# Tokens dealt anew to eight cores: one row of 264 per core, one halo, and the sample tokens' convolution on GpSimd

**Profiler page.** The page is one execution under the profiler, slowest core; times in us unless marked ns, Lnnn a source line. Parts: engine busy times, 40 slices in busy tenths (PEclk is TensorE's granted clock), DMA queues, the critical chain, the costliest instruction groups (busy, mean ns, idle before and its releaser), DMA issues.

```text
span 350.0 us, 6759 instructions; the slowest of 8 cores (347.2 to 350.0 us)
## 1 busy us (share of the span) xinstructions
PE 335.1 (96%) x2586; PEld 328.9 (94%) x2586; DVE 275.9 (79%) x415; ACT 209.6 (60%) x359; POOL 51.6 (15%) x57
## 2 busy tenths in 40 slices
PE   5899999999999999999999999999999999999990
PEld 5799878999999999999999999999999999999990
DVE  1667989998876987769988998999988567887434
ACT  2774357354543878777668688888874647655100
POOL 0001522133331100000002100000000002463003
PEclk9699999999999999999999999999999999999996
DMA  6998533554444565555555565555554545553003
GB/s 119 350 303 262 186 121 121 180 172 144 168 137 164 182 193 181 184 180 175 185 174 173 184 195 186 186 181 184 179 181 170 170 161 182 180 182 120 2 0 125
DMA packets 18208, 59.66 MB, mean 170 GB/s; under 512 B 1984, under 2 KB 3392, under 8 KB 18176
## 3 DMA queue, kind: packets, MB, share of 16 engines
q1 hardware_dynamic: 17600, 58.19, 51.0%
q10 hardware_dynamic: 576, 1.05, 1.2%
HBM read 57.83 MB, written 1.40 MB: 169 GB/s over the span
## 4 chain that ended last, share of the span: by engine, by line
PE 91%; DVE 4%; DMA 2%; issue 0%; DVEq 0%; POOL 0%; ACT 0%; SPq 0%
PE acc L1086 83%; PE acc L1104 3%; DMA xa<-in_x_t 2%; DVE xs L820 1%; DVE w_lo L638 1%; PE acc L1067 1%; PE acc L1122 1%; PE acc L1118 1%; PE acc L1049 1%; PE acc L1140 0%; PE acc L1056 0%; DVE h_lo L826 0%; PE acc L1030 0%; PE acc L1040 0%; PE acc L1065 0%
## 5 line engine op out<-in xcount | busy, mean ns | idle before, releaser
L1086 PE MATMUL acc<-h_hi,w_hi 128*128 128x264 f32 (+2 forms) x544 | 155.9, 287 | 0.0
L1086 PE MATMUL acc<-h_hi,w_lo 128*128 128x264 f32 (+2 forms) x544 | 155.3, 285 | 0.0
L1086 PE MATMUL acc<-h_lo,w_hi 128*128 128x264 f32 (+2 forms) x544 | 155.1, 285 | 0.0
L638 DVE TENSOR_TENSOR w_lo<-w_raw,w_hi 128x1024 fp32r<-128x1024 f32 x102 | 128.2, 1264 | 12.0 <-ACT w_hi L482 3.4
L482 ACT ACTIVATE w_hi<-w_raw 128x1024 fp32r<-128x1024 f32 x102 | 107.3, 1056 | 31.0 <-DMA w_raw<-in_w_all 27.5
L1086 PEld LDWEIGHTS acc<-h_lo,w_hi 128*128 128x128 f32 x544 | 102.4, 188 | 0.1
L1086 PEld LDWEIGHTS acc<-h_hi,w_hi 128*128 128x128 f32 x544 | 102.3, 188 | 0.1
L1086 PEld LDWEIGHTS acc<-h_hi,w_lo 128*128 128x128 f32 x544 | 102.3, 188 | 0.0
L516 ACT ACTIVATE tap<-glu,col 128x256 f32<-128x256 f32 x120 | 51.2, 499 | 1.5 <-issue 0.4
L732 DVE TENSOR_TENSOR acc<-acc,tap 128x1024 f32<-128x1024 f32 x29 | 35.6, 1228 | 3.6 <-ACT tap L516 2.2
L1086 PE MATMUL acc<-out_hi,w_lo 128*128 128x264 f32 x128 | 36.3, 284 | 0.0
(11 more groups left out here) (152 smaller groups left out, 410.5 us busy)
## 6 DMA issues: line engine op xcount, KB each, us to landing
w_raw<-in_w_all SPq DMA_DIRECT2D x102, 512.0 KB, 3.4
w_raw<-in_w_all ACTq DMA_DIRECT2D x4, 256.0 KB, 9.2
xa<-in_x_t SPq DMA_DIRECT2D x3, 325.0 KB, 10.7
out_y_t<-xa SPq DMA_DIRECT2D x3, 264.0 KB, 2.5
lnv<-in_lnv_rows SPq DMA_DIRECT2D x1, 512.0 KB, 10.4
col<-in_cols SPq DMA_DIRECT2D x1, 370.0 KB, 12.6
xa<-in_x_t SPq DMA_DIRECT2D x2, 162.5 KB, 7.2
bsx<-in_bs_rows SPq DMA_DIRECT2D x1, 272.0 KB, 9.1
```

What stands on the lines that cost most here:

```text
L638: dve.tensor_tensor(w_lo[s][:, :], w_raw[s][:, :], f(w_hi[s]), ALU.subtract).then_inc(w_lo_done, 1)
L1086: ins = pe.matmul(bank(key, n), wt[s][:, wk], part[:, k, c0:c0 + n], start=(k == 0 and m == 0), stop=(k == nk - 1 and m == 2))
```

**Timings so far.**

| what | before |
|---|---|
| time, median of 3 runs | 351.5 us (351.31 to 351.82) |
| the profiled execution's own time | 351.76 us |
| its span on the slowest core | 350.0 us (all cores: 347.2 to 350.0) |
| TensorE products, busy | 335.1 us (96%) |
| VectorE busy | 275.9 us (79%) |
| ScalarE busy | 209.6 us (60%) |
| GpSimd busy | 51.6 us (15%) |
| chain that ended last | PE 91%, DVE 4%, DMA 2% |
| weight split on VectorE (L638), 102 times | 128.2 us, 1264 ns each |
| tap additions on VectorE (L732), 29 times | 35.6 us, 1228 ns each |
| bytes moved by DMA | 59.66 MB, 170 GB/s |

**Computes.**

```python
h = rmsnorm(x, g_pre)
proj = h @ w_in                       # 1024 -> 12*512 + 4*1024
a_u, a_v, a_z, b_a, b_b, b_z, c_x, c_z, d_b, d_c, d_x, d_z, gate_logits = split(proj)
v_n = layernorm(a_v)                  # whole chunks of 128 tokens are mixed (the 64 sample tokens: one of 64)
out_a = a_u * (tril(w_s) @ v_n + b_s) * silu(a_z)
glu = b_a * sigmoid(b_b)
ext_b = concat([conv_state, glu])     # state: 30 rows, zeros for the prompt
out_b = silu(layernorm(causal_depthwise(ext_b, 31 taps) + bias)) * silu(b_z)
ext_c = concat([pool_state, c_x])     # state: 15 rows
out_c = (multiscale_pool(ext_c) @ pool_w) * pool_scale * silu(c_z)
ext_d = concat([short_state, d_c * d_x])   # state: 2 rows
out_d = d_b * causal_depthwise(ext_d, 3 taps) * silu(d_z)
merged = sum(sigmoid(gate_logits[n] + b_gate[n]) * (out[n] @ w_branch[n]) for n in range(4))
x = x + rmsnorm(merged @ w_out, g_post)
# returned too: v_n of the sample tokens, the last 30, 15 and 2 rows of ext_b, ext_c, ext_d of both sequences
```

**Modification.** The 2112 tokens are taken as one sequence and dealt 264 in a row per core, so that the last core has 200 prompt tokens and all 64 sample tokens, and the others prompt tokens alone. Ahead of its own tokens each core takes 56 earlier ones: the furthest that any core must go back to the start of a chunk of 128. x then has 320 columns and no separate sample chunk. The first eight units have 294 columns instead of 324, CX 280 instead of 294, DC and DX 266 instead of 268. On every core columns 200 to 263 are treated as a second segment; its halo is copied from the tokens ahead of it, times `keep` (1, on the last core 0), plus the state. The mixing matrices and masks are laid out by the host for each core: a product over 264 output columns, one over 128 and one over 64 for each head, added up in PSUM. The convolution of segment A (200 tokens) stays as it was, that of segment B (64 tokens) goes to GpSimd, one tap per unit.

```diff
-PT = SEQ // NCORES
-ST = DEC // NCORES
-W = ST + PT
-OWN = 2 * CH
-NB = OWN + W
-NH = NB + DEC
-CHUNKS = PT // P
+W = (SEQ + DEC) // NCORES
+SA, SB = W - DEC, DEC
+BACK = max(W * c % P for c in range(NCORES))
+OWN = BACK
+NH = BACK + W
+NB = CH + W
+AHEAD = OWN - CH
+CHUNKS = 2
+MIXES = [(1, 0, W), (0, 0, P), (2, SA, W)]
+MIX_AT = [0, W, W + P]
+MIX_W = W + P + SB
...
-FIRST = {"BB": 0, "BA": 0, "CX": OWN - 2 * PH, "DC": OWN - 2 * SH, "DX": OWN - 2 * SH}
+FIRST = {"CX": OWN - PH - PH % 2, "DC": OWN - SH, "DX": OWN - SH}
...
-SAMPLE_AT = AT["G", 1, 4]
+SECOND_STEPS = [u for u, (n, ph, i) in enumerate(UNITS) if (n in ("G", "BR") and ph < 2) or n in ("DC", "DX", "DB")][:CK]
...
-    xa, xc = sb("xa", [P, KT, 1 + NB]), sb("xc", [P, KT, DEC])
+    xa = sb("xa", [P, KT, 1 + NH])
...
+    def second_halo(h):
+        return slice(SA, SA + h), slice(SA + h, SA + 2 * h)
...
     # SyncE
-        sp.dma_start(xc[:, :, :], xc_t[:, :, :]).then_inc(x_chunk_loaded, 16)
...
+            if u == EARLY - 1 + SLOTS:
+                sp.dma_start(ws, ws_t).then_inc(ws_loaded, 16)
...
     # GpSimd
+        def second_tap(t):
+
+            def product(t, out):
+                at = CH + SA + t
+                return pool.tensor_tensor(out, glu[:, :, at:at + SB], taps_w[:, :, t:t + 1].to_broadcast([P, CT, SB]), ALU.mult)
+
+            if t == 0:
+                pool.wait_ge(glu_ready, 1)
+                product(0, conv_b[:, :, :])
+                product(1, prod_b[:, 1, :, :])
+                return
+            if t + 1 < CK:
+                product(t + 1, prod_b[:, (t + 1) % 3, :, :])
+            pool.drain()
+            pool.tensor_tensor(conv_b[:, :, :], conv_b[:, :, :], prod_b[:, t % 3, :, :], ALU.add)
+            if t == CK - 1:
+                pool.drain()
+                pool.tensor_tensor(cb[:, :, SEG_B], conv_b[:, :, :], conv_bias.unsqueeze(2).to_broadcast([P, CT, SB]),
+                                   ALU.add).then_inc(second_conv_done, 1)
...
-            if (name, i) == ("V", 1):
-
-                pool.wait_ge(const_loaded, 16 * len(CONSTS))
-                pool.tensor_tensor(ws[:, :, :], ws[:, :, :], mask[:, :].unsqueeze(1).to_broadcast([P, CT, P]), ALU.mult)
-                pool.tensor_tensor(ws8[:, :, :], ws8[:, :, :], mask8[:, :].unsqueeze(1).to_broadcast([DEC, CT, ST]), ALU.mult)
-                pool.drain().then_inc(mask_done, 1)
...
             if (name, i) == ("V", KT // 2 - 1):
                 inverse_root("V", v_rstd[:, :], v_in[:, :])
+                pool.wait_ge(const_loaded, 16 * len(CONSTS))
+                pool.wait_ge(ws_loaded, 16)
+                for c in range(CT):
+                    pool.tensor_tensor(ws[:, c, :], ws[:, c, :], mask[:, :], ALU.mult).then_inc(mask_done, 1)
             if name == "CX":
 
                 pool.wait_ge(cx_copied, i + 1)
-                pool.tensor_tensor(cx[:, i, 0:PH], cx[:, i, 0:PH], halo_c[:, i, :], ALU.add).then_inc(cx_ready, 1)
+                _, to = second_halo(PH)
+                pool.tensor_tensor(cx[:, i, to], cx[:, i, to], halo_c[:, i, :], ALU.add).then_inc(cx_ready, 1)
...
     # ScalarE
-                    at = ST + CH + t
                     for c in range(CT):
-                        ins = act.activation(tap[:, t % 2, c, :], glu[:, c, at:at + PT], ACT.Copy, scale=c1("conv_w", c * CK + t))
+                        ins = act.activation(tap[:, t % 2, c, :], glu[:, c, t:t + SA], ACT.Copy, scale=c1("conv_w", c * CK + t))
...
     # VectorE
                 dve.wait_ge(tap_ready, t)
-                dst = cb[:, :, OWN_P] if t == CK - 1 else conv_ps
+                dst = cb[:, :, SEG_A] if t == CK - 1 else conv_ps
                 dve.tensor_tensor(dst, conv_ps, tap[:, t % 2, :, :], ALU.add).then_inc(tap_used, 1)
...
-        dve.tensor_tensor(xs[:, :, chunk], xc[:, :, :], xa[:, :, 0:1].to_broadcast([P, KT, DEC]), ALU.mult)
-        dve.drain()
-        dve.tensor_tensor(xs[:, :, chunk], xs[:, :, chunk], r_bc[:, chunk].unsqueeze(1).to_broadcast([P, KT, DEC]), ALU.mult)
-        dve.drain().then_inc(xs_chunk_ready, 1)
         LOWS = {3: 6, 7: 7}
         for k in range(KT):
-            dve.scalar_tensor_tensor(xs[:, k, own], x[:, k, :], xa[:, k, 0:1], r_bc[:, own], ALU.mult,
+            dve.scalar_tensor_tensor(xs[:, k, :], x[:, k, :], xa[:, k, 0:1], r_bc, ALU.mult,
                                      ALU.mult).then_inc(xs_ready, 1)
...
     # TensorE
-            pe.wait_ge(mask_done, 1)
+            pe.wait_ge(mask_done, c + 1)
             pe.wait_ge(vn_ready, 1)
             out, head = bank(f"X{c}"), slice(c * P, (c + 1) * P)
-            pe.matmul(out[:, OWN_S], v_n[0:DEC, CHUNKS, head], ws8[:, c, :], start=True, stop=True)
-            for t in range(CHUNKS):
-                ins = pe.matmul(out[:, ST + t * P:ST + (t + 1) * P], v_n[:, t, head], ws[:, c, :], start=True, stop=True)
+            for n, ((t, a, b), at_) in enumerate(zip(MIXES, MIX_AT)):
+                m = P if t < CHUNKS else DEC
+                ins = pe.matmul(out[:, a:b], v_n[0:m, t, head], ws[0:m, c, at_:at_ + b - a], start=(n == 0), stop=(n == 2))
```

More of the change, by code:

```diff
@@ L37 @@
 EPS = 1e-6
-PT = SEQ // NCORES
-ST = DEC // NCORES
-W = ST + PT
-OWN = 2 * CH
-NB = OWN + W
-NH = NB + DEC
-CHUNKS = PT // P
+W = (SEQ + DEC) // NCORES
[6 more added lines that the diff above has]
+CHUNKS = 2
+assert NH == CHUNKS * P + DEC and W * NCORES == SEQ + DEC and BACK >= CH
+MIXES = [(1, 0, W), (0, 0, P), (2, SA, W)]
+MIX_AT = [0, W, W + P]
+MIX_W = W + P + SB
 GL, CL, DL = (W + 2 * h for h in (CH, PH, SH))
@@ L233, in build @@
     at[0] = late_at
-    merged, mg_hi = sb("merged", [P, KT, W]), sb("mg_hi", [P, KT, W], F32R)
+    merged = sb("merged", [P, KT, W])
+    ws = sb("ws", [P, CT, MIX_W], addr=at[0])
+    mg_hi = sb("mg_hi", [P, KT, W], F32R)
+    assert CT * MIX_W <= KT * W
     pooled_hi, pooled_lo = sb("pooled_hi", [P, CT, W], F32R), sb("pooled_lo", [P, CT, W], F32R)
-    out_hi, out_lo = [None, sb("out_hi1", [P, CT, W], F32R)], [None, sb("out_lo1", [P, CT, W], F32R)]
+    out_hi = [None, sb("out_hi1", [P, CT, W], F32R)]
+    assert at[0] >= late_end
+    mask = sb("mask", [P, MIX_W], addr=at[0])
+    out_lo = [None, sb("out_lo1", [P, CT, W], F32R)]
     at[0] = scaled_at = max(at[0], late_end)
@@ L270, in build @@
     tmp = sb("tmp", [P, 2, W])
[L271 removed]
+    tap = sb("tap", [P, 2, CT, SA])
     x_sum = sb("x_sum", [P, NH])
[L273 removed]
+    r_in, r_col = sb("r_in", [P, 4]), sb("r_col", [P, 4])
     yg = sb("yg", [P, KT, W], addr=h_lo_at)
[L276 removed]
+    poolw = sb("poolw", [P, CT, P], addr=gate_at)
     poolw_hi, poolw_lo = sb("poolw_hi", [P, CT, P], F32R), sb("poolw_lo", [P, CT, P], F32R)
[L278 removed]
+    bsx = sb("bsx", [P, CT, W])
     col = sb("col", [P, NCOLS])
@@ L339, in token_tiles, with with_halo, own @@
         nt = -(-n // P)
-        assert n % nt == 0
+        while n % nt:
+            nt += 1
         return nt, n // nt
[L343 to L356, removed]
+    def with_halo(h):
+        return [(slice(0, h + SA), slice(0, h + SA)), (slice(h + SA, h + W), slice(2 * h + SA, 2 * h + W))]
+    def own(h):
+        return slice(h, h + SA), slice(2 * h + SA, 2 * h + W)
+    def second_halo(h):
+        return slice(SA, SA + h), slice(SA + h, SA + 2 * h)
+    SEG_A, SEG_B = slice(0, SA), slice(SA, W)
+    CONSTS = [(poolw, pool_w), (bsx, bs_rows.partition_broadcast(P)), (mask, mask_t),
               (lnv, lnv_rows.partition_broadcast(P))]
@@ L455, in _ @@
                 pool.wait_ge(d_ready, CT)
-                for src, name_ in ((glu[:, :, GL - CH:GL], "conv_p"), (glu[:, :, ST:ST + CH], "conv_s"),
-                                       (cx[:, :, CL - PH:CL], "pool_p"), (cx[:, :, ST:ST + PH], "pool_s"),
-                                       (d_in[:, :, DL - SH:DL], "short_p"), (d_in[:, :, ST:ST + SH], "short_s")):
+                for src, name_ in ((glu[:, :, SA:SA + CH], "conv_p"), (glu[:, :, GL - CH:GL], "conv_s"),
+                                   (cx[:, :, SA:SA + PH], "pool_p"), (cx[:, :, CL - PH:CL], "pool_s"),
+                                   (d_in[:, :, SA:SA + SH], "short_p"), (d_in[:, :, DL - SH:DL], "short_s")):
                     pool.tensor_copy(states[:, :, STATES[name_]], src)
                 pool.drain().then_inc(states_ready, 1)
+            for t, step in enumerate(SECOND_STEPS):
+                if step == u:
+                    second_tap(t)
             if u == VAR_AT:
@@ L582, in _ @@
                 act.wait_ge(acc_done, DONE[key])
-                src = bank(key, CL)
-                act.activation(halo_to(cx[:, i, :], PH), halo_from(src, PH), ACT.Copy)
-                for a, b in pieces(PH):
+                src = bank(key, PH + PH % 2 + W)[:, PH % 2:]
+                for a, b in with_halo(PH):
                     act.activation(cx[:, i, b], src[:, a], ACT.Copy)
+                a, b = second_halo(PH)
+                act.activation(cx[:, i, b], src[:, a], ACT.Copy, scale=c1("keep"))
```

(81 more changed lines are left out.)

87 lines of the change are left out of this document (36 added, 51 removed).

**Outcome.** Change in run time: -1.7%.

The change made the kernel faster: 345.5 us (median of 8 runs, 344.55 to 346.55) against 351.78 us for the kernel before beside it (8 runs), a ratio of 0.9826 with a 95% interval of 0.981 to 0.9843, or 6.3 us less. The profiled execution took 346.32 us, 344.4 us of it on the slowest core.

A forecast was written before the change was run, and what follows sets the result against it. The prediction took TensorE to bound the kernel, busy 39.00 of 39.00 us between 145 and 184 us. Savings on its path less 0.5 us for dearer mixing summed to 3.2 us less: 348.3 us, range 346.6 to 351.2 us.

The forecast's parts named there:

- TensorE bounds the kernel: Between 145 and 184 us TensorE is busy 39.00 of 39.00 us, while VectorE has some 6 us left.
- 30 columns less in the first eight panels: In the 144 products of panels 3 to 8, 30 columns fewer each take 1.9 us off the path.
- its 0.3 us: At the start, where the first two panels wait for their operands, 0.3 us come off the path.
- Two scalings of 0.69 us off VectorE: Ahead of panels 7 and 8, losing both chunk scalings ends TensorE's two waits for split weights, 0.6 us less.
- The pooling products: 14 columns fewer in each of the 96 pooling products take 0.6 us off the path.
- the mixing: Mixing of a head goes from 0.32 + 0.64 us to about 1.1 us with 456 columns, adding 0.5 us in all.
- The two columns of DC and DX: 2 columns fewer in the DC and DX products take 0.2 us off the path.
- A column costs about 0.45 ns: Pace of TensorE's products, from 324 columns every 0.149 us and 264 columns at 0.122 us each.
- GpSimd's convolution off the path: GpSimd's 61 more operations delay 10 to 15 us, taken up by VectorE's freed 7 us, its reserve and four units' lead.
- The masks ahead of the first pooling halo hold back VectorE: Four masks, now ahead of that halo, hold VectorE back 5 to 8 us, a little under the split weights' lead.
- The strongest way to the other side: Masks and convolution on GpSimd delay weight splits beyond their lead; TensorE waits about 5 us, 353.5 us; slower given 0.13.

**Why the prediction had the direction right and the size wrong.**

The forecast was 348.3 us, 3.2 us less than before, with a range down to 346.6 us. The kernel took 345.5 us, 6.3 us less, for two causes. Ahead of the first value product it gained 4.0 us in the profiled execution, where 2.9 us were expected; about 0.4 us of that is the granted clock of the first 15 us, which differed between the two executions. Behind it, it gained 2.3 us, nearly all of it because each product that reads h became faster (121.5 to 122.0 ns before, 120.0 after), which wasn't in the sum at all. That alone is worth 2.8 us, and a dearer mixing takes part of it back.

- **TensorE bounds the kernel: right.** It was busy for 39.00 of 39.00 us in the middle of the kernel before and after, and every term that counted was a change in its work or in its waits.
- **30 columns less in the first eight panels: right in the pace, too much on the path.** Apart from stops a product took 147.4 to 149.7 ns before and 135.8 to 138.0 ns after, about 1.8 us in 144 products, where 1.9 were forecast. But TensorE then stopped 0.56 us ahead of the first value product, and with 320 instead of 294 columns in these panels the stretch from the sums of squares to the values was only 0.57 us longer, the whole kernel 1.7 us (347.2 us). The start-up ahead of the sums of squares gave about 1.0 us at equal clock, where some 0.7 us were due by the forecast (an estimate: its 0.3 us and the columns of 30 products).
- **Two scalings of 0.69 us off VectorE, entered as 0.6 us: this term was mis-sized.** The 0.6 us left out most of what TensorE lost there. Counted between starts, the two stops for split weights ahead of panels 7 and 8 cost 0.21 and 0.57 us, a third one ahead of the values 0.43 us, and the product behind each 0.1 us more, about 1.5 us. With two such operations put back into the kernel after, the stretch from the sums of squares to the values took 19.41 instead of 17.88 us: they were worth 1.5 us there, and beside panels of nearly the old width also some 1.5 us (20.30 us in the kernel before, 18.45 us with 320 columns and no scalings). (The whole kernel took 346.4 us, 0.9 us more; its start varies by more than the rest between cores and runs.)
- **The pooling products: right; the mixing: too cheap.** 96 products with 280 instead of 294 columns went from about 136.5 to 129.6 ns, 0.7 us, where 0.6 us were forecast. The mixing stage is 0.65 us longer with the faster products in it. At the old pace, with the layout of h put back, it was 0.89 us longer, where 0.5 us were forecast. The two columns of DC and DX, 0.2 us in the forecast, can't be told apart from the change of pace.
- **"A column costs about 0.45 ns", and equal columns equal time: here the sum missed a term.** Products of 264 columns that read h went from 121.5 to 122.0 ns to 120.0 ns. The change had altered the layout of h: rows 1280 bytes apart instead of 1296, read from another place. With the old layout put back into the kernel after, all else of the change kept, and only the weight tiles behind h moved on by 256 bytes, it took 348.4 us instead of 345.5, and the stretch of 1272 products 155.30 instead of 153.66 us (before the change 155.01). Shifting h by 64 bytes gave 348.6 us, shifting only its low part by 128 bytes 348.7 us. This is the term that put the time below the range: with the old layout it would have been 348.4 us, within 0.1 us of the forecast. The lighter traffic beside TensorE, 200 columns per tap instead of 256, was the same in that run and is not the cause.
- **GpSimd's convolution off the path: right.** A weight split beside it took 1.44 instead of 1.23 us, an addition into PSUM was not slowed, and without its middle taps the kernel took 345.1 us (344.71 to 345.9), the same as with them, with every stage of TensorE unchanged to 0.2 us. The Trainium skill, SBUF — State Buffer, under "SBUF: two separate sides", says that VectorE and GpSimd share a pair of ports that one of them holds for a whole instruction, for VectorE when it has two SBUF inputs; the trace agrees: the split reads two tiles of SBUF, the addition has one operand in PSUM.
- **The masks ahead of the first pooling halo hold back VectorE: it came shorter.** Four masks took 5.55 us on GpSimd, and VectorE waited 2.4 us for the halo instead of the 5 to 8 us forecast. TensorE didn't wait.
- **The strongest way to the other side (TensorE waits 5 us for split weights, 353.5 us) did not happen:** it had no wait for a split weight after the first panels.

The closeness of 348.4 to 348.3 us is partly luck: there the chunk scalings gave 0.9 us more than forecast, the narrower panels less, the mixing cost 0.4 us more, and the gate stage was 0.3 us longer than before instead of a little shorter. These misses nearly cancel.

What stays open is which property of the layout sets the pace. It isn't a row start at a multiple of 64 bytes (the kernel before with that took 352.2 us, 121.7 to 122.1 ns a product), nor at a multiple of 128 bytes with rows 1280 bytes apart (122.2 ns with the low part moved), nor the distance of the two parts alone (122.0 to 122.3 ns with both moved). The whole layout of h as after, put into the kernel before with the weights left in place, even made it slower, 354.5 us, with 126.7 ns in most gate panels and 120.0 to 121.9 ns in others. So the place of h counts, but something beyond it takes part. Where the weights lie is one candidate: they were 256 bytes further on in all three runs that lost the gain, and no run moved them alone. What ran before is another: among the gate panels, only ones behind a branch panel ran at 126.7 ns. Neither was tried.

**What to carry to other kernels.**

Before summing up what a change takes off two engines that wait for each other, count what the waiting one loses from start to start over the whole stretch, the next hand-over included: here the stops that were looked at were set down for 0.6 us, and taking the work away was worth 1.5 us. A change that alters the row length or the start of a tile that TensorE streams, or what lies behind it, can move the pace of every product that reads it; where a kernel is bound by such products, measure the pace of consecutive starts and try a few layouts, and put the old layout back, with all other tiles where they are, before crediting the rest of the change. Work given to GpSimd was free here as long as what it slowed on VectorE was several units ahead of its use.

**What was not expected of the hardware.**

- The same product, 264 columns at a granted clock of 1.00, ran at four steady paces: 120.0, 121.5 to 122.3, 126.7 ns, and 120.9 ns for the branch results, in kernels that differ in where the streamed tile and the weights lay. Within a kernel the pace was the same on every core: the stretch of 1272 products took 153.66 us on seven of eight cores of the kernel after and 153.67 on the eighth. The cause is open. The Trainium skill, SBUF — State Buffer, in the same section "SBUF: two separate sides", states that only the port pair of VectorE and GpSimd contends among the engines and that TensorE never waits there; leaving out GpSimd's taps indeed left the pace at 120.0 ns, and no run here says what the differing paces are.
- Also within one kernel the pace wasn't fixed by the shape: with the layout of after in the kernel before, 23 of the 32 gate panels ran at 126.7 ns, others at 120.0 to 121.9 ns and the DB and DZ panels at 120.0 to 121.5 ns, with the same tiles of h. In the kernel after, one DC and DX pair with 266 columns ran at 120.0 ns and the other three at 123.3 ns.
- The time to the sums of squares differs by 3 us between cores of one execution (22.18 to 25.16 us before, 20.67 to 23.94 us after): between 12 and 14 us the granted clock of TensorE was 0.50 (1.2 GHz) on one core and 1.00 (2.4 GHz) on another, with the same list of instructions. Over the profiled executions, cores at 0.50 in these two microseconds came 1.5 us later on average than cores at 1.00 (24.4 against 22.9 us with 324 columns in the first panels). In the kernel before, the slowest core was the one with the latest start.
